# Position biases and masks of two attention mixers: added by identity matmuls, or multiplied in by VectorE after the exponential

**Profile.** One profiled execution on the slowest core, in us unless ns is written; L12 is line 12 of the kernel. 1 busy time (PEld: TensorE's weight loads), 2 busy tenths in 40 slices (PEclk: granted clock), 3 DMA queues, 4 the chain that ended last, 5 costly groups with the idle time before them and its releaser, 6 DMA issues.

```text
span 2603.9 us, 46650 instructions; the slowest of 8 cores (2592.6 to 2603.9 us)
## 1 busy us (share of the span) xinstructions
PE 2451.3 (94%) x17636; PEld 1299.1 (50%) x17944; DVE 1037.2 (40%) x1815; ACT 919.1 (35%) x1260; POOL 297.9 (11%) x356
## 2 busy tenths in 40 slices
PE   3899999989999999999989899998999999999998
PEld 1456666654444444444435566676444444444443
DVE  1664433334445314132266434342444462322326
ACT  2466665442223410101154666645222261011012
POOL 3410010000002100000130100000000120000002
PEclk9899999999999999999999999999999999999999
DMA  9314322112224442333332111121222422222213
GB/s 206 62 17 81 59 38 64 26 25 37 37 43 122 81 81 49 66 65 65 82 122 31 18 19 27 22 64 20 37 37 37 106 73 41 41 41 38 44 25 130
DMA packets 66536, 148.37 MB, mean 57 GB/s; under 512 B 6592, under 2 KB 19456, under 8 KB 64272
## 3 DMA queue, kind: packets, MB, share of 16 engines
q0 software_dynamic: 55712, 99.76, 24.0%
q1 hardware_dynamic: 10608, 45.61, 5.0%
HBM read 228.12 MB, written 16.97 MB: 94 GB/s over the span
## 4 chain that ended last, share of the span: by engine, by line
PE 87%; issue 3%; DVE 3%; DMA 3%; ACT 3%; POOL 0%; DVEq 0%; ACTq 0%; POOLq 0%
PE ps L681 75%; PE ps L680 11%; ACT sb_PT L925 1%; DMA sb_WS<-wada 1%; DMA sb_WS<-win 1%; DVE sb_OTM L1084 1%; DVE sb_W L1021 1%; ACT sb_HT L901 0%; DVE sb_W L1019 0%; DVE sb_RCP L1078 0%; DVE sb_XT L986 0%; DVE sb_TMPF L995 0%; DMA sb_WS<-wfi 0%; DVE sb_XT L1122 0%; POOL sb_W L1158 0%
## 5 line engine op out<-in xcount | busy, mean ns | idle before, releaser
L681 PE MATMUL ps<-sb_HT,sb_WS 128*128 128x512 bf16 (+1 forms) x5631 | 1311.9, 382 | 40.8 <-DMA sb_WS<-win 11.1
L681 PEld LDWEIGHTS ps<-sb_HT,sb_WS 128*128 128x128 bf16 (+1 forms) x5760 | 553.4, 98 | 691.6 <-issue 64.4
L925 ACT ACTIVATE sb_PT<-ps 128x1024 bf16<-128x1024 f32 x392 | 395.9, 1024 | 269.8 <-PE ps L680 265.0
L681 PE MATMUL ps<-sb_W,sb_WS 128*128 128x512 bf16 x1881 | 415.4, 379 | 2.9 <-DVE sb_W L1129 0.6
L953 ACT ACTIVATE sb_TMPF<-ps 128x512 f32<-128x512 f32 x176 | 104.7, 597 | 696.2 <-PE ps L681 696.2
L1129 DVE TENSOR_TENSOR sb_W<-ps,sb_TMPF 128x512 bf16<-128x512 f32 x176 | 121.3, 691 | 484.7 <-PE ps L681 472.2
L681 PEld LDWEIGHTS ps<-sb_W,sb_WS 128*128 128x128 bf16 x1920 | 187.5, 98 | 226.7 <-issue 1.6
L680 PEld LDWEIGHTS ps<-sb_W,sb_PT 128*128 128x128 bf16 x3792 | 180.0, 97 | 148.5 <-issue 81.5
L680 PE MATMUL ps<-sb_W,sb_PT 128*128 128x65 bf16 x3792 | 212.5, 193 | 39.8 <-DVE sb_OTM L1084 16.8
L947 ACT ACTIVATE sb_TMPF<-ps 128x512 f32<-128x512 f32 x192 | 114.7, 597 | 377.0 <-PE ps L681 373.6
L1122 DVE SCALAR_TENSOR_TENSOR sb_XT<-ps,sb_modT,sb_XT 128x512 f32<-128x512 f32 x256 | 186.4, 748 | 153.9 <-PE ps L681 151.8
(11 more groups left out here) (79 smaller groups left out, 1456.0 us busy)
## 6 DMA issues: line engine op xcount, KB each, us to landing
sb_WS<-wada POOLq DMA_DIRECT2D x48, 512.0 KB, 7.9
sb_WS<-wfi POOLq DMA_DIRECT2D x44, 512.0 KB, 5.4
sb_WS<-wmg POOLq DMA_DIRECT2D x48, 384.0 KB, 4.9
sb_XT<-x SPq DMA_DIRECT2D x8, 2048.0 KB, 17.1
sb_WS<-win POOLq DMA_DIRECT2D x60, 256.0 KB, 4.4
sb_WS<-wfo POOLq DMA_DIRECT2D x24, 512.0 KB, 5.3
xs<-sb_XT SPq DMA_DIRECT2D x4, 2048.0 KB, 6.3
sb_XT<-xs SPq DMA_DIRECT2D x4, 2048.0 KB, 16.1
```

The costliest lines, as they stand in the source:

```text
L681: return e.matmul(o, lhsT=l_, rhs=r_, start=st, stop=sp)
L925: i = e.activation(out=PTF[:, pp * 1024:(pp + 1) * 1024], in_=PSA[:, base * GS:(base + 2) * GS], func=AF.Exp)
```

**Old kernel.**

| | whole span 2603.9 us | A of the first layer, 119 to 184 us | C of the first layer, 397 to 520 us |
|---|---|---|---|
| TensorE busy, us | 2451.3 (94%) | 61.58 | 116.56 |
| VectorE busy, us | 1037.2 (40%) | 42.22 | 48.98 |
| ScalarE busy, us | 919.1 (35%) | 43.40 | 57.67 |
| TensorE share of the chain that ended last | 87% | | |

**Task.**

```python
# A: chunks of 64 frames, band of own chunk + 2 before; grouped keys (2 key heads), sinks
dist = A_PREV_CHUNKS * CHUNK + qi[:, None] - si[None, :]
alibi = -alibi_slopes(A_HEADS).reshape(A_KV_HEADS, g, 1, 1) * jnp.abs(dist).astype(jnp.float32)
scores = jnp.where(valid, scores + alibi, NEG_INF)
probs = jax.nn.softmax(jnp.concatenate([scores, sink_col], axis=-1), axis=-1)[..., :-1]
# B: logits plus the sum of log forget gates, causal per frame
sc = sc + cq[..., :, None] - cum[:, :, None, :]
# C: own chunk + 8 before, learned bias of the clipped distance
rel_idx = jnp.clip(dist, -REL_CLIP, REL_CLIP) + REL_CLIP
bias = rel_table[:, rel_idx].astype(jnp.float32)
sc = jnp.einsum('bqhd,bshd->bhqs', qc, kc).astype(jnp.float32) * scale + bias
p = jax.nn.softmax(sc, axis=-1)
```

**Change tried.** The identity matmuls of A and C are gone. The tables are exponentiated once by ScalarE (`EA` for ALiBi, `EB` for the bias of a C pair), and after each step's exponential VectorE multiplies the weights in PT by the table and writes zeros where the mask falls (a memset of 64 partitions, seen as int32); the Values then wait for that. In C the zeros and products are limited to the key tiles that need them. C's Values run two steps behind instead of one. B keeps its triangular mask on TensorE.

```diff
+    def weigh(self, v):
+        if v.sid > self.weighed:
+            self.weighed = v.sid
+            if v.stage == "A":
+                parts = [(0, v.m - v.parts[0][0], v.m - v.parts[0][0])]
+            else:
+                parts = [(off, m0 - j, m1 - j) for (j, off, m0, m1) in v.parts if m0 - j < 2 or m1 - j == 4]
+            if v.stage != "B" and parts:
+                self.put(Weigh(v.sid, v.stage, v.l, v.p, v.n, v.s, v.g, v.m, tuple(parts)))
     def values(self):
         v = self.held.pop(0)
+        self.weigh(v)
...
             self.put(score)
+            if self.held:
+                self.weigh(self.held[-1])
...
-                               96 + (10 if l == 0 and i < 4 else 0))
+                               96 + (10 if l == 0 and i < 4 else 0), 1 if i < 4 else 2)
...
# tensor, Score of A
-                    mm(e, PS[base], identb[:, :], alibi[:, it.m - j, it.p * 4:it.p * 4 + 4, :], True, False)
-                    i = mm(e, PS[base], KA[it.p][:, tl(j)], QA[:, :, tl(it.m)], False, True)
+                    i = mm(e, PS[base], KA[it.p][:, tl(j)], QA[:, :, tl(it.m)], True, True)
# tensor, Score of C
-                            if nb:
-                                mm(e, PS[base + hh][:, off:off + nb * 128], identb[:, :],
-                                   BIASC[:, it.s, hh * 256 + k0 * 128:hh * 256 + (k0 + nb) * 128], fresh[hh], True, True)
-                            if k1 == 4:
-                                mm(e, PS[base + hh][:, off + wd - 128:off + wd], identb[:, :], mask4[:, :], fresh[hh], True, True)
# tensor, Values
                 w.wait_ge("exp", it.sid)
+                if ("weighed", it.sid) in weighed:
+                    w.wait_ge("weighed", it.sid)
# scalar
+                e.activation(out=EAF, in_=EAF, func=AF.Exp).then_inc(*s_vec.up(("exp alibi",)))
+            elif t is Bias:
+                e.activation(out=EB[:, it.s, :, :].rearrange("p h t -> p (h t)"), in_=BST[:, :], func=AF.Exp).then_inc(
+                    *s_biasc.up(("biasc", it.l, it.n)))
# vector
-                    e.scalar_tensor_tensor(out=BIASC[:, it.s, hh * 256:(hh + 1) * 256], in0=BST[:, hh * 256:(hh + 1) * 256],
-                                           scalar=rlast[:, h:h + 1], in1=mask0[:, :], op0=ALU.subtract, op1=ALU.add).then_inc(
+                    e.tensor_scalar(out=BST[:, hh * 256:(hh + 1) * 256], in0=BST[:, hh * 256:(hh + 1) * 256],
+                                    scalar1=rlast[:, h:h + 1], scalar2=None, op0=ALU.subtract).then_inc(
+            elif t is Weigh:
+                w.wait_ge("exp", it.sid)
+                if it.stage == "A":
+                    p = PT[:, 2 * slot, :].rearrange("p (h q) -> p h q", h=4)
+                    e.tensor_tensor(out=p, in0=p, in1=EA[:, k, it.p * 4:it.p * 4 + 4, :], op=ALU.mult).then_inc(
+                        *s_wgt.up(("weighed part", it.sid)))
+                    w.wait_ge("weighed part", it.sid)
+                    rows, c0 = (HS[1], 0) if k == 0 else (HS[0], 32)
+                    z = PTZ[rows, slot * 512:slot * 512 + 256].rearrange("p (h q) -> p h q", h=4)[:, :, c0:c0 + 32]
+                    e.memset(z, 0).then_inc(*s_wgt.up(*keys))
+                else:
+                    for n, (off, k0, k1) in enumerate(it.parts):
+                        if k0 < 2:
+                            wd = (min(k1, 1) - k0 + 1) * 128
+                            i = e.tensor_tensor(out=p[:, :, off:off + wd], in0=p[:, :, off:off + wd],
+                                                in1=EB[:, it.s, :, k0 * 128:k0 * 128 + wd], op=ALU.mult)
+                            if k0 == 0 or k1 == 4:
+                                i.then_inc(*s_wgt.up(("weighed part", it.sid, n)))
+                                w.wait_ge("weighed part", it.sid, n)
+                        if k0 == 0:
+                            i = e.memset(zero[HS[1], :, off // 2:off // 2 + 32], 0)
+                        if k1 == 4:
+                            z = (off + (k1 - k0) * 128) // 2 + 32
+                            i = e.memset(zero[HS[0], :, z:z + 32], 0)
```

More of the change, by code:

```diff
@@ L60 @@
 Score = namedtuple("Score", "sid stage l p n s g m w parts base bn0 bn1")
+Weigh = namedtuple("Weigh", "sid stage l p n s g m parts")
 Values = namedtuple("Values", "sid stage l p n s g m parts gid first acc bn ends")
@@ L83, in __init__ @@
         self.held = []
+        self.weighed = -1
         self.pend = []
@@ L530, in build @@
     work = plan()
+    weighed = set(("weighed", it.sid) for it in work.items if type(it) is Weigh)
     nc = bass.Bass("TRN2", target_bir_lowering=False)
@@ L557, in build @@
     alibi_d = din("alibi", [128, 2 * 8 * 128], BF16)
-    mask0_d = din("mask0", [128, 256], BF16)
-    mask4_d = din("mask4", [128, 128], BF16)
     augc_d = din("augc", [6, S], BF16)
@@ L577, in build @@
     RCP = sb("RCP", [128, 2, 2, 4], F32)
-    BIASC = sb("BIASC", [128, 2, 512], BF16)
+    EB = sb("EB", [128, 2, 2, 256], BF16)
     BST = sb("BST", [128, 512], F32)
@@ L581, in build @@
     trimask = sb("trimask", [128, 128], BF16)
-    alibi = sb("alibi", [128, 2, 8, 128], BF16)
-    mask0 = sb("mask0", [128, 256], BF16)
-    mask4 = sb("mask4", [128, 128], BF16)
+    EA = sb("EA", [128, 2, 8, 128], BF16)
     onesb = sb("onesb", [128, 128], BF16)
@@ L602, in build @@
     PTF = PT[:, :, :].rearrange("p a t -> p (a t)")
+    PTZ = PTF.bitcast(mybir.dt.int32)
+    EAF = EA[:, :, :, :].rearrange("p a h q -> p (a h q)")
     PSA = nc.alloc_psum_tensor("ps", [128, 8 * GS], F32)
@@ L656, in build @@
     s_biasc = signal("biasc")
+    s_less = signal("bias_less")
+    s_wgt = signal("weighed")
     s_score = signal("score")
@@ L769, in tensor @@
                     w.wait_ge("kept", (it.l, "C", it.p, 1, 3))
-                    w.wait_ge("biasc", it.l, it.n)
                     w.wait_ge("zero c", it.l, it.s)
                     fresh = [True, True]
[L773 to L777, removed]
-                            if nb:
-                                mm(e, PS[base + hh][:, off:off + nb * 128], identb[:, :],
-                                   BIASC[:, it.s, hh * 256 + k0 * 128:hh * 256 + (k0 + nb) * 128], fresh[hh], True, True)
-                                fresh[hh] = False
-                            if k1 == 4:
-                                mm(e, PS[base + hh][:, off + wd - 128:off + wd], identb[:, :], mask4[:, :], fresh[hh], True, True)
-                                fresh[hh] = False
                     for (j, off, m0, m1) in it.parts:
@@ L906, in scalar @@
                 e.activation(out=expsink[:, :], in_=sinkb[:, :], func=AF.Exp).then_inc(*s_vec.up(("expsink",)))
+                e.activation(out=EAF, in_=EAF, func=AF.Exp).then_inc(*s_vec.up(("exp alibi",)))
+            elif t is Bias:
+                w.wait_ge("bias less", it.l, it.n)
+                if it.n > 5:
+                    w.wait_ge("weighed all", it.l, it.n - 2)
+                elif it.l > 0:
+                    w.wait_ge("weighed all", it.l - 1, it.n + 2)
+                e.activation(out=EB[:, it.s, :, :].rearrange("p h t -> p (h t)"), in_=BST[:, :], func=AF.Exp).then_inc(
+                    *s_biasc.up(("biasc", it.l, it.n)))
             elif t is LogF:
@@ L1056, in vector @@
                 w.wait_ge("const")
[L1057 to L1060, removed]
                 for hh in range(2):
                     h = it.l * 8 + 2 * it.p + hh
-                    e.scalar_tensor_tensor(out=BIASC[:, it.s, hh * 256:(hh + 1) * 256], in0=BST[:, hh * 256:(hh + 1) * 256],
-                                           scalar=rlast[:, h:h + 1], in1=mask0[:, :], op0=ALU.subtract, op1=ALU.add).then_inc(
-                        *s_biasc.up(("biasc", it.l, it.n)))
+                    e.tensor_scalar(out=BST[:, hh * 256:(hh + 1) * 256], in0=BST[:, hh * 256:(hh + 1) * 256],
+                                    scalar1=rlast[:, h:h + 1], scalar2=None, op0=ALU.subtract).then_inc(
+                        *s_less.up(("bias less", it.l, it.n)))
+            elif t is Weigh:
+                w.wait_ge("exp", it.sid)
+                slot = it.sid % 4
+                keys = [("weighed", it.sid)]
+                if it.stage == "A":
+                    w.wait_ge("exp alibi")
+                    k = it.parts[0][1]
+                    p = PT[:, 2 * slot, :].rearrange("p (h q) -> p h q", h=4)
[6 more added lines that the diff above has]
+                else:
+                    w.wait_ge("biasc", it.l, it.n)
+                    keys.append(("weighed all", it.l, it.n))
+                    p = PT[:, 2 * slot:2 * slot + 2, :]
+                    zero = PTZ[:, slot * 512:(slot + 1) * 512].rearrange("p (h q) -> p h q", h=2)
+                    for n, (off, k0, k1) in enumerate(it.parts):
+                        done = keys if n == len(it.parts) - 1 else [("weighed part", it.sid, n, 1)]
+                        if k0 < 2:
[10 more added lines that the diff above has]
```

(10 more changed lines are left out.)

**After the run.** Run time went up by 2.1%.

The changed kernel takes 2661.45 us against 2605.51 us of the kernel before, a ratio of 1.0212 (95% interval 1.0194 to 1.0229): slower by 56 us. The prediction was 2624 us, with a range that ended at 2652 us. In some executions of every kernel the cores of one die ran at a lower clock; the ratios leave those out, and where the profiled execution was such a one (the third and the fourth experiment), its stretches are read from a core of the other die.

What follows compares the result with a forecast made beforehand. TensorE, 94% busy, was taken to bound the kernel, with A becoming VectorE's stage. From 2605 us, A's loss of 46 and C's gain of 27 gave 2624 us, range 2592 to 2652.

Steps and rivals of the forecast that it cites:

- the gain that it gave C: In C, TensorE saves some 4.5 us in each of six pairs with projections between their steps, 27 us.
- the gap inside a step of A: On VectorE in A, a dependent pair leaves 0.10 us between product and memset.
- That A becomes VectorE's stage: In A, products with V wait for VectorE, so TensorE's savings buy nothing; 23 us longer per layer, 46 in both.
- The cost of a step of A: VectorE's product and memset cost about 0.6 us per step net of overlap, 37 us for a layer's 62 steps.
- the 85 us: VectorE's ordered work in A per layer: 42.2 us already busy, 37 for steps, 6 for normalisation gaps.
- 62 us for A before: The time A's steps took in a layer of the kernel before, set against 85 us of VectorE work.
- the 36 us: TensorE time of C's identity products: 192 of 256 columns at 0.105 us, 304 of 128 at 0.053 us.
- a time of about 2657 us: Case of A's products running at the float32 0.69 us: A loses another 33 us.

Runs made afterwards that it cites:

- the third: Against the changed kernel: A's zeros come from its exponentiated table, with no memset in A; 2621.86 and 2634.74 us, ratio 1.0089 to the kernel before.
- the fourth experiment: Against the kernel with C as changed and A on TensorE: C's bias and mask left out; 2579.65 and 2580.65 us, ratio 0.9904 to the kernel before.

**Why the prediction had the direction right and the size wrong.**

A, B and C are the three attention branches. A step is one run of scores on TensorE, exponential on ScalarE and product with V on TensorE (Values). Weighing a step is VectorE's product of its exponentials with the table, in A always followed by a memset of the masked part. C runs as four pairs of heads in each layer, and in the first three TensorE works off projections between the steps.

The main cause of the loss is A, where the weighing made VectorE's queue the limit. A grew from 65.6 to 93.9 us and from 65.9 to 93.6 us in the two layers, 56.0 us together, as much as the kernel lost. With A's bias and mask put back on TensorE alone, and C left as changed, the kernel took 2599.5 us: A's part of the change costs 62 us. The prediction had this cause. Its size came out wrong by the gain that it gave C (19 us too much), by the gap inside a step of A (some 10 us in each layer, in part hidden by another slip) and by B (12 us, put at nothing).

- **That A becomes VectorE's stage: right.** The prediction said that the products with V wait for VectorE's weighing and that what TensorE sheds in A buys nothing. In A VectorE was busy 73.2 of 93.9 us, most of its stillness was gaps between its own dependent operations, and TensorE waited 30 us for the memsets.
- **The cost of a step of A: too small.** The prediction took 0.6 us for a step, 85 us for A, and 46 us of loss in both layers. The durations were right (product 0.42, memset 0.165 us), the product's by the likeness to a conversion of the same size. The failed term was the gap: 0.10 us had been read between two short operations, and it was counted as all but cancelled by overlap. Behind the product the memset waits 0.15 us, and from product to product it is 0.76 us. 62 times the missing 0.16 us is 10 us in each layer, and A took 94 us instead of 85. That the loss of A was missed by only 10 us in both layers (56 against 46) is in part luck: the 85 us, in which the busy time of a stretch of 65 us stands, were set against 62 us for A before, where A took 65.6; against those the forecast would have been 19 us in each layer. Without the memset, the zeros coming from the table, A took 75.9 us: 18 of the 28 us that the change adds to a layer's A are the memset and its gap, 10 the product.
- **The gain of C: the failed step.** The prediction gave C 27 us in the six pairs with projections between their steps, because VectorE had room there (49 of 123 us busy). C gave 7.9 us. What TensorE sheds was estimated right: with bias and mask of C left out and A on TensorE, TensorE was busy 18 us less in C in a layer, the half of the 36 us, and C took 140.9 us instead of 155.0, 14 us in each layer, 28 in both (with Values two steps behind, which was not tried apart). But the prediction charged nothing for the weighing that takes their place. It raises VectorE's busy time in C from 55.4 to 92.2 us in a layer, in order, ahead of the copies of projections and the normalisations for which TensorE waits, and takes 10 of the 14 us back: with A on TensorE, C took 150.4 us with the weighing and 140.9 without. A busy share of 61% is not room when others wait on the same queue.
- **B: not in the sum.** B has no weighing, yet it took 7.8 and 4.3 us more on the slowest core, and 4.4 or 4.5 us more in the first layer on the seven others. With A on TensorE and C as changed B took 213.0 and 208.1 us against 211.4 and 206.1 before, so 1.6 and 2.0 us come from C's part of the change, and the rest came with A's. Behind A's slow stage, in which TensorE was busy 60.8 of 93.9 us, the granted clock was 0.64 for 8.5 us at the start of B, part of them at 1.2 GHz, where it had been 1.00 before; by 8.5 times the missing 0.36 I estimate that at 3 us on this core. For C's part the trace shows ScalarE waiting 1.92 us for VectorE's half of the new table, with B's next exponential behind it in its queue. That was not tried by itself, but with C's weighing left out and its tables still made, B took 213.0 us in the first layer as well, so those 1.6 us are not the weighing's.

The prediction's sum was +46 - 27 = +19 us. The measured one is +56 in A, +12 in B, -8 in C and -4 in the rest, together 56 us. The prediction also named a time of about 2657 us, should the products take 0.69 us as float32 ones; the measured 2661 us lie near it by chance, since the bf16 product took 0.419 us. The Trainium skill, VectorE: DVE Perf Modes, section Rules for kernel authors, gives dense bf16 from SBUF to SBUF twice the rate in a product of two tensors; here it is 419 ns against 692 ns for a float32 operation of two tensors of the same size (a subtraction), a ratio of 1.65, so the trace agrees in the direction and falls short of 2; a bf16 product of half the size took 282 ns, so not all of the time goes with the size.

Whether A waits for the amount of VectorE's work or for the length of the chain was told apart only in part. With the memsets on GpSimd, the chain no shorter, A took 81.4 us: 12.5 of the 18 us that fall away without any memset. So the amount is the larger part, and the chain has a share. In C the weighing adds 4.1 us of waits of TensorE for the zeros, 2.6 for copies of projections and 3.9 for normalisations, and takes 2.7 off those for ScalarE; how much of the 10 us would stay if only the Values were delayed was not tried.

**What to carry to other kernels.**

Work moved from the busiest engine to an idle-looking one is priced as a chain in order: count each operation from start to start with the gap that a dependency adds (0.76 us here for 0.42 + 0.165 us of work), add it to what the stage already has on that engine, and compare with the stage's time, not with the engine's share of the whole span. Even where the queue has room, charge the delay of what stands behind the new work in it, because the engine that was relieved waits for that too. A mask that is to be multiplied in belongs into the table that is multiplied anyway: in A that took 18 us less in each layer than a memset behind the product.

**What the runs showed of the hardware that was not expected.**

Two products of 512 bf16 elements that do not depend on each other took 0.75 us together on VectorE when A's zeros came from the table, so the second started 0.33 us after the first, before its 0.42 us were over. A memset that waits for the product started 0.56 us behind it (169.31 to 169.87 us in the timeline of the changed kernel). So the operation that waited for the one before it started 0.23 us later than the one that did not; a memset without the wait was not tried. The timeline of A in the kernel with the zeros in the table, two products in one row:

```profile
148.95 0.75 DVE L1083 TENSOR_TENSOR sb_PT<-sb_PT,sb_EA 128x512 bf16<-128x512 bf16 x2
```

The Trainium skill, VectorE: DVE Perf Modes, section The DRAIN you can't avoid, reports a chain of copies that takes the same time with a semaphore behind each and with one at the end. No run here leaves the signals out: each of the two products signals a semaphore too, and still they start 0.33 us apart; the 0.56 us are those of an operation that waits for such a signal.

The granted clock of TensorE was lower behind the stage in which VectorE held it up. Busy time by engine and granted clock (the third number from the end) in the first microseconds of B, in the kernel before and in the changed one:

```profile
185.50:240.00 54.50, 50.27 (x689) 34.50 (x697) 21.17 (x44) 36.42 (x39) 12.08 (x13) 1.00 0.34 57
```

```profile
211.00:219.50 8.50, 8.50 (x97) 5.71 (x95) 1.66 (x6) 4.61 (x6) 8.50 (x10) 0.64 0.16 21
```

In the changed kernel TensorE was busy throughout this stretch, at a mean of 0.64 of its full clock; ahead of it, in A, it had been busy 60.8 of 93.9 us. All eight cores show a clock below 1.00 between 207 and 219.5 us. In the kernel before, with 61.5 of 65.6 us busy in A, the clock stayed at 1.00 there, and so it did with A alone put back on TensorE. It is not so behind every held-up stage: with A's zeros in the table TensorE was busy 55.5 of 75.9 us in A, and the clock was 1.00 from 192.5 to 230 us on core 4. So an engine that another one holds up in one stage can run slower in the next, but need not.
